# Modulation row products of a diffusion backbone: split weights and three rounded passes in the first phase

**Trace summary.** How to read it: one execution, slowest core, us unless ns; L and a number is a source line. 1 busy time by engine, 2 the same in 40 slices (tenths; PEclk the granted TensorE clock), 3 DMA queues, 4 the chain that set the end, 5 groups by cost and what they waited for, 6 DMA issues and landing times. The chain is left out here.

```text
span 2047.1 us, 26417 instructions
## 1 busy us (share of the span) xinstructions
PE 1889.6 (92%) x8523; PEld 1526.3 (75%) x8523; DVE 1529.7 (75%) x1518; ACT 1073.1 (52%) x995; POOL 186.3 (9%) x229
## 2 busy tenths in 40 slices
PE   7799999999789799999999999687899999999993
PEld 2578677786668578888888888576688888888882
DVE  4765747567343588989898988545798989898985
ACT  4222132222331277777777776433577777777772
POOL 5102122112200200000000000200200000000002
PEclk9899999999989699999999999787999999999997
DMA  7565756566362499999999997422999999999994
GB/s 271 175 224 175 253 144 213 174 215 223 103 257 76 178 407 387 393 391 400 396 389 401 376 405 285 165 84 82 394 391 391 394 393 396 388 393 397 387 391 154
DMA packets 138462, 599.22 MB, mean 293 GB/s; under 512 B 15715, under 2 KB 27923, under 8 KB 88252
## 3 DMA queue, kind: packets, MB, share of 16 engines
q1 hardware_dynamic: 114234, 516.88, 65.2%
q0 software_dynamic: 11216, 38.93, 5.8%
q10 hardware_dynamic: 12980, 43.02, 5.3%
HBM read 548.89 MB, written 53.54 MB: 294 GB/s over the span
## 5 line engine op out<-in xcount | busy, mean ns | idle before, releaser
L1353 DVE TENSOR_TENSOR moe_wl<-raw,moe_wh 128x2048 fp32r<-128x2048 f32 x388 | 874.3, 2288 | 79.6 <-ACT moe_wh L1267 74.4
L1267 ACT ACTIVATE moe_wh<-raw 128x2048 fp32r<-128x2048 f32 x388 | 720.1, 1911 | 144.5 <-PE moe_pg L377 101.5
L375 PE MATMUL heads_pj<-heads_wh,hTh 128*128 128x512 f32 (+1 forms) x512 | 199.4, 389 | 25.3 <-DVE heads_wl L729 12.7
L375 PE MATMUL moe_pg<-moe_wh,moe_xh 128*128 128x512 f32 x528 | 209.2, 396 | 3.3 <-DVE moe_xl L1359 1.7
L377 PE MATMUL moe_pg<-moe_wh,moe_xl 128*128 128x512 f32 x528 | 206.3, 391 | 0.0
L376 PE MATMUL moe_pg<-moe_wl,moe_xh 128*128 128x512 f32 x528 | 205.4, 389 | 0.0
L375 PE MATMUL moe_pu<-moe_wh,moe_xh 128*128 128x512 f32 x512 | 203.3, 397 | 0.0
L375 PE MATMUL moe_pd<-moe_wh,moe_hh 128*128 128x512 f32 x512 | 202.6, 396 | 0.0
L377 PE MATMUL moe_pu<-moe_wh,moe_xl 128*128 128x512 f32 x512 | 200.5, 392 | 0.0
L377 PE MATMUL moe_pd<-moe_wh,moe_hl 128*128 128x512 f32 x512 | 200.1, 391 | 0.0
L376 PE MATMUL moe_pu<-moe_wl,moe_xh 128*128 128x512 f32 x512 | 199.6, 390 | 0.0
(11 more groups left out here) (306 smaller groups left out, 2780.5 us busy)
## 6 DMA issues: line engine op xcount, KB each, us to landing
raw<-in_moe_w_gate_dram SPq DMA_DIRECT2D x132, 1024.0 KB, 7.8
raw<-in_moe_w_up_dram SPq DMA_DIRECT2D x128, 1024.0 KB, 7.9
raw<-in_moe_w_down_dram SPq DMA_DIRECT2D x128, 1024.0 KB, 9.1
head_raw<-in_w_mod_dram SPq DMA_DIRECT2D x80, 512.0 KB, 6.4
ys_scr<-tok ACTq DMA_DIRECT2D x34, 512.0 KB, 8.2
head_raw<-in_ret_w_in_dram SPq DMA_DIRECT2D x32, 512.0 KB, 5.1
tok<-xs_scr ACTq DMA_DIRECT2D x32, 512.0 KB, 9.0
xs_scr<-heads_zero POOLq DMA_DIRECT2D x25, 512.0 KB, 7.4
```

What stands on the lines that cost most here:

```text
L375: pe.matmul(out, lhs[0], rhs[0], start=start, stop=False)
L1267: act.activation(wh[:, c % RING:c % RING + 2], raw[:, c % RAW:c % RAW + 2], ACT.Copy).then_inc(hi, 1)
L1353: dve.tensor_tensor(wl[:, c % RING:c % RING + 2], raw[:, c % RAW:c % RAW + 2], f(wh[:, c % RING:c % RING + 2]), ALU.subtract).then_inc(lo, 1)
```

**Starting point.**

| | us |
|---|---|
| median of 3 runs | 2045.55 (2044.57 to 2047.74) |
| the profiled execution | 2048.69, span 2047.1 |
| busy in the whole span | PE 1889.6, DVE 1529.7, ACT 1073.1 |
| last low part of the first phase ends | 61.5 |
| first matmul of the next phase starts | 66.26 |
| one bias addition to a row (DVE L297), mean | 0.673 |

**Computes.**

```python
c_act, cc_act = jax.nn.silu(c), jax.nn.silu(c_ctx)
mx = jnp.split(c_act @ w_mod[i] + b_mod[i], N_MOD, axis=-1)      # w_mod[i]: 1024 x 6144
mc = jnp.split(cc_act @ w_mod[i] + b_mod[i], N_MOD, axis=-1)
hx = _rmsnorm(x, norm_mix[i]) * (1.0 + mx[1]) + mx[0]            # x: 512 x 1024
hc = _rmsnorm(ctx, norm_mix[i]) * (1.0 + mc[1]) + mc[0]          # ctx: 256 x 1024
```

**Modification.** SiLU(c) and every weight piece are split into a high part (ScalarE, a copy with conversion to float32r) and a low part (VectorE, a subtraction). The row product of each slice becomes three matmuls: high by high, high by low, low by high. The split pieces are kept, two of each, in the tail of the tiles `hTh` and `hTl`, from slice k = 2 on; so high and low parts of k = 2 and up wait until all eight products are done. A raw piece's place in the ring is free after the subtraction, no longer after the product. On ScalarE and VectorE the old work is put in another order around the eight splits.

```diff
+        wmh, wml = (m[:].rearrange("p k c -> p (k c)")[:, 2 * NTOK * P:2 * NTOK * P + 8 * H].rearrange(
+            "p (s k n) -> p s k n", s=2, k=4) for m in (hTh, hTl))
@@ SyncE
-                        sp.wait_ge(chunk_used, c - 3)
+                        sp.wait_ge(w_lo, c - 3)
@@ TensorE
-                    pe.wait_ge(w_in[c], 16)
+                    pe.wait_ge(w_lo, c + 1)
                     for k in range(4):
                         kk = (c % 2) * 4 + k
-                        mm = pe.matmul(pm[i % 2][0:2, :], cT[:, kk:kk + KT + 1:KT], wm[:, c % 4, k, :],
-                                       start=kk == 0, stop=kk == KT - 1)
+                        mm = three(pe, pm[i % 2][0:2, :], tuple(m[:, kk:kk + KT + 1:KT] for m in (cTh, cTl)),
+                                   (wmh[:, c % 2, k], wml[:, c % 2, k]), kk == 0, kk == KT - 1)
                     mm.then_inc(chunk_used, 1)
@@ ScalarE
+                act.activation(cTh[:], pc[:, 0:2 * KT], ACT.Copy).then_inc(cT_hi, 1)
...
+                def weights_hi(c):
+                    act.wait_ge(w_in[c], 16)
+                    if c >= 2:
+                        act.wait_ge(chunk_used, c - 1)
+                    act.activation(wmh[:, c % 2], wm[:, c % 4], ACT.Copy).then_inc(w_hi, 1)
+                weights_hi(0)
                 act.wait_ge(lg, 1)
                 act.wait_ge(s_dist, 16 * 8)
...
-                for tb in range(NTOK):
-                    squares(tb)
-                for tb in range(NTOK):
-                    act.wait_ge(tr, 2 * tb + 1)
-                    act.activation(xT[:, 0:4, tb * P:(tb + 1) * P], pT[2 * (tb % 2)][:, :].rearrange("p (k c) -> p k c", k=4),
-                                   ACT.Copy).then_inc(copied_a, 1)
+                weights_hi(1)
+                squares(0)
+                weights_hi(2)
+                squares(1)
+                squares(2)
+                squares(3)
+                weights_hi(3)
+                squares(4)
+                copy_T(0)
+                squares(5)
+                weights_hi(4)
+                copy_T(1)
+                copy_T(2)
+                weights_hi(5)
+                copy_T(3)
+                copy_T(4)
+                weights_hi(6)
+                copy_T(5)
+                weights_hi(7)
...
                 for k in range(KT):
                     act.wait_ge(columns, 4 if k >= 4 else 2)
+                    if k >= 2:
+                        act.wait_ge(chunk_used, NCH)
@@ VectorE
+                dve.wait_ge(s_cTs, 1)
+                dve.wait_ge(cT_hi, 1)
+                dve.tensor_tensor(cTl[:], cT[:], f(cTh[:]), ALU.subtract).then_inc(cT_lo, 1)
...
                     dve.wait_ge(hi, k + 1)
+                    if k >= 2:
+                        dve.wait_ge(chunk_used, NCH)
                     dve.tensor_tensor(hTl[:, k], hf[:, k % 2], f(hTh[:, k]), ALU.subtract).then_inc(lo, 1)
...
+                def weights_lo(c):
+                    dve.wait_ge(w_hi, c + 1)
+                    dve.tensor_tensor(wml[:, c % 2], wm[:, c % 4], f(wmh[:, c % 2]), ALU.subtract).then_inc(w_lo, 1)
+
+                weights_lo(0)
+                weights_lo(1)
                 dve.wait_ge(s_b, 32)
                 row(0)
                 mean(0)
+                weights_lo(2)
                 mean(1)
                 normed(0)
                 mean(2)
                 normed(1)
                 mean(3)
                 normed(2)
-                copy_T(0)
+                weights_lo(3)
                 mean(4)
                 normed(3)
+                copy_T(0)
                 mean(5)
                 normed(4)
+                weights_lo(4)
+                row(1)
                 copy_T(1)
-                row(1)
                 copy_T(2)
                 normed(5)
                 dve.wait_ge(s_ncol, 1)
                 column(0)
-                for tb in range(3, NTOK):
-                    copy_T(tb)
+                weights_lo(5)
+                copy_T(3)
+                copy_T(4)
+                weights_lo(6)
+                copy_T(5)
                 column(1)
+                weights_lo(7)
...
                 low_part(0)
+                row(2)
                 low_part(1)
-                row(2)
+                row(3)
                 low_part(2)
                 low_part(3)
-                row(3)
                 column(2)
                 column(3)
```

More of the change, by code:

```diff
@@ L103, in phase_first @@
         wm = sb("wm", [P, 4, 4, H])
+        wmh, wml = (m[:].rearrange("p k c -> p (k c)")[:, 2 * NTOK * P:2 * NTOK * P + 8 * H].rearrange(
+            "p (s k n) -> p s k n", s=2, k=4) for m in (hTh, hTl))
+        cTh, cTl = sb("cTh", [P, 2 * KT], F32R), sb("cTl", [P, 2 * KT], F32R)
+        w_hi, w_lo, cT_hi, cT_lo = sem("w_hi"), sem("w_lo"), sem("cT_hi"), sem("cT_lo")
         xt, xT = sb("xt", [P, NTOK, D]), sb("xT", [P, KT, NTOK * P])
@@ L154, in _ @@
                 pe.transpose(pc[:, 2 * KT:3 * KT], nrow[:], ident[0:KT, 0:KT]).then_inc(s_cT, 1)
-                pe.wait_ge(s_cTs, 1)
+                pe.wait_ge(cT_lo, 1)
                 def transpose_row(i):
@@ L219, in squares, with copy_T @@
                     act.activation(junk[:], xt[:, tb, :], ACT.Square, accum_out=ss[:, tb:tb + 1]).then_inc(sq, 1)
+                def weights_hi(c):
[3 more added lines that the diff above has]
+                    act.activation(wmh[:, c % 2], wm[:, c % 4], ACT.Copy).then_inc(w_hi, 1)
+                def copy_T(tb):
+                    act.wait_ge(tr, 2 * tb + 1)
+                    act.activation(xT[:, 0:4, tb * P:(tb + 1) * P], pT[2 * (tb % 2)][:, :].rearrange("p (k c) -> p k c", k=4),
+                                   ACT.Copy).then_inc(copied_a, 1)
+                weights_hi(0)
                 act.wait_ge(lg, 1)
```

**Outcome.**

| | before | changed |
|---|---|---|
| median of 7 runs, us | 2047.74 (2042.32 to 2049.76) | 2058.24 (2053.65 to 2062.58) |
| the profiled execution: time / span | 2048.69 / 2047.1 | 2062.58 / 2060.8 |
| last product of the first phase ends | 50.3 | 62.6 |
| last low part of the first phase ends | 61.5 | 75.7 |
| first matmul of the next phase starts | 66.3 | 80.5 |

The account below looks back on a forecast made before the run. VectorE was taken to bound the first phase: from 25.85 us, 1.9, 1.1, 11.5, 7.0 and 2.5 led to 49.9, and a 15.9 us tail to 65.8 against 61.5. That 4.3 us more gave 2049.8 us, range 2045.5 to 2055.

Parts of the forecast that it names:

- The kernel moves by what the end of the first phase moves: First 62 us, before a barrier every engine passes: a later phase end, forecast at 4.3 us, delays the kernel equally.
- VectorE becomes the limit, taken in order: First phase: VectorE, used in order, gets a subtraction of 2.29 us per weight piece, 18.3 us in all, and limits.
- Five subtractions at 2.3 (11.5): VectorE after the fourth weight piece lands at 25.85 us: five weight subtractions at 2.3 us, 11.5 us in all.
- 1.9 for a rounding, 1.1 of backlog, 7.0 of old work, 2.5 of waiting: VectorE's path from 25.85 us: fourth piece's rounding, backlog, old copies, scalings and a bias addition, waits; with subtractions, 49.9 us.
- The tail of eight low parts, 15.9 us: End of first phase, after 49.9 us: eight low parts, two bias additions and the columns take 15.9 us, little hidden.
- the forecast 65.8: End of the first phase: 65.8 us, where the kernel before ended at 61.5, so 4.3 us more.
- TensorE gains 0.7 us for a piece: First phase's row products: twelve passes at 0.23 us take 2.8 us, 0.7 less per piece, about 3.8 over five.
- The strongest other way, 2041.8 us, with TensorE's saving of 3.8 us whole: First phase: subtractions fit VectorE's old waits, TensorE stays the limit and saves 3.8 us, giving 2041.8; no separate chance given.

**Why the prediction was wrong in size: GpSimd held VectorE up.**

The prediction was 2049.8 us, 4.3 us over the 2045.55 known then, with a range to 2055. Measured were 2058.24 against 2047.74, 10.5 us more.

The main cause of the outcome is work put on VectorE in the first phase: eight subtractions, needed to split the weights, which the phase then waits for. With one pass per product the phase's last low part ended at 68.9 us with the subtractions and at 56.7 us without them. The whole kernel took 2055.3 us with them and 2043.5 us without them, which can't be told from the kernel before (ratio 0.9986, 0.9971 to 1.0001). Close to half of the loss that the profile shows, 6.3 of 14.2 us, comes from something more special: two of the subtractions ran beside GpSimd's work on the decays and took 6.06 and 3.82 us instead of 2.29. With that work left out they took 2.29 and 2.27 (one execution), and the phase ended at 68.5 us instead of 75.7; the kernel before ended it at 61.5. With the same work moved to VectorE, the stretch from the fifth subtraction on took the same 31.7 us as with the work left out.

Point by point:

- *The kernel moves by what the end of the first phase moves.* Right: the two profiled executions lie apart by 14.2 us at the first matmul of the next phase, and by 13.7 us at their end.
- *VectorE becomes the limit, taken in order.* Right in direction. It was busy for all of 40 to 50 us, where TensorE's busy time fell from 10.0 to 6.1 us. But VectorE is part of a loop, not the limit alone: it waits in order for TensorE's products and for ScalarE's roundings, which wait for copies of TensorE's transposes. With one pass instead of three the phase ended 6.8 us earlier, up to 2.4 of them owed to an earlier start, though all subtractions were still made.
- *"Five subtractions at 2.3 (11.5)".* This is the step that failed. The five took 2.28, 6.06, 3.82, 2.29 and 2.29, together 16.7 us, 5.2 more than the term. Their length was taken from the expert phase, where 388 of them average 2.29 us; but GpSimd does next to nothing there (nothing at all from 900 to 1000 us of the changed kernel's trace), and in the first phase it was at work for 11 us just where two of them fell. With GpSimd's operations left out, the stretch from the fifth subtraction to the end of the phase took 31.7 us instead of 38.0. The Trainium skill, page "SBUF — State Buffer", section "SBUF: two separate sides", says that VectorE and GpSimd share one pair of ports as an "exclusive lock", held for the whole instruction, and that VectorE needs it in a two-port mode, or with two SBUF inputs against a GpSimd operation that reads SBUF. The trace agrees: the fifth subtraction ended 2.15 us after GpSimd's multiplication did, and with one pass per product, copies from PSUM weren't held up by the same multiplication.
- *1.9 for a rounding, 1.1 of backlog, 7.0 of old work, 2.5 of waiting.* These are terms of the path to the end of the eighth subtraction: the fourth piece's rounding, work left over, VectorE's old work, and waits. Together with the subtractions they gave 49.9 us; it was 59.6. With GpSimd's work left out it was 52.3, so even there the forecast was 2.4 us short. Of the 7.3 us between the two runs, 0.9 lay before the fifth subtraction.
- *The tail of eight low parts, 15.9 us.* Right: 16.1 us from the eighth subtraction to the end. The waits for all products that the place of the split weights brings cost 0.9 us when put into the kernel before alone. So the phase ended 9.9 us later than the forecast 65.8: 6.3 us for the stretch beside GpSimd's work, 0.9 before it, 2.4 in the terms above and 0.3 in the tail.
- *TensorE gains 0.7 us for a piece.* Only at the full clock. A piece's twelve passes took 2.8 us at 0.23 us each, against 3.5 us before; after an idle time of 4.8 us the granted clock was at its lower level, a pass started every 0.43 us and the piece took 5.1. The first, the fifth and part of the third product ran so. The kernel before shows it too: its fourth product took 5.3 us, and the granted clock of 20 to 30 us was 0.83. The Trainium skill, page "TensorE: Matmul & The Clock Gate", section "Wait — 56ns, not 53.3ns?", has 426.7 and 215.7 ns between matmuls of 512 columns at the two levels; the trace's 0.43 us agrees with it, and its 0.23 us is some 6% longer.
- *The strongest other way, 2041.8 us, with TensorE's saving of 3.8 us whole.* It needed the subtractions to fit in VectorE's old waits. They don't: in the kernel before those waits were 11.0 us for TensorE's transposes and 6.0 us for its first product, and they are the waits of an engine that takes its work in order.

What stays open is the rest of the loss: between the end of 61.5 us before and 68.5 us without GpSimd's work lie 7.0 us, in which the added work, the order and TensorE's clock aren't priced one by one. The 12 us for the subtractions were measured with one pass per product; with all three passes they weren't taken out. Keeping TensorE's clock up wasn't tried.

**What to carry to other kernels.**

A full-precision product that is replaced by three rounded passes pays for its split on other engines, so add up those engines in the stretch where the split falls, in their order, and not only the passes saved: here 0.7 us saved on TensorE per piece stood against 2.3 us on VectorE and 1.9 on ScalarE. Before a duration is carried over from another phase, look at what GpSimd does beside it in both; an operation in the kernel before that takes longer than its like, here a scaling of 1.49 us among those of 0.75, is the sign. Where VectorE becomes the limit, GpSimd's elementwise work in SBUF should be placed where VectorE idles or reads PSUM, which wasn't tried here; and that place has to be checked for waits of its own, since moving the same work to VectorE won only 2.4 us and brought a wait of 5.5 us.

**What the runs showed of the hardware.**

- VectorE and GpSimd excluded each other by whole instructions, as far as these traces show. A subtraction of 128x2048 with both inputs in SBUF took 6.06 us beside a GpSimd multiplication of 4 partitions x 2046, and a scaling of 128x1024 in SBUF took 3.76 us instead of 0.75; two copies of 128x512 from PSUM took 1.27 us beside the same multiplication, and one beside none takes 0.68. ScalarE's rounding of 128x2048, at 39.2 us in the changed kernel, kept its 1.90 us. It goes both ways: GpSimd's addition of 4x1023 took 4.29 us beside a subtraction, against 2.34.
- Small operands don't make it short: the GpSimd multiplication touches 4 partitions only, and takes 4.5 us; VectorE does it in 2.28.
- The same kernel's medians of 7 to 30 executions lay between 2047.07 and 2048.38 us for the kernel before, single ones between 2037.37 and 2054.86. A loss of a few microseconds in a phase is better read from the trace than from the time.
